# A hybrid decoder step on one core: ten projection pieces per layer are issued ahead of other steps

## What was changed

Ten fillers per layer stand ahead of other mixer steps; no instruction is added or removed.

| taken from ahead of | put ahead of | pieces |
|---|---|---|
| `a_sq 0` (28 to 25) | `a_rows` (11 to 14) | 3 |
| `b_lora 0` (53 to 52) and `b_kk` (21 to 20) | `lev_y 1 1` and `lev_y 1 2` (each 1 to 2) | 2 |
| `b_fin 1` (13 to 12), after it | `lev_y 2 1` (1 to 2) | 1 |
| `c_nat 1` (8 to 4) | `c_nat 0` (0 to 4) | 4 |

Everything between a giver and a taker stands at another place by as many pieces. Of the last row, the four pieces are a `g_sum`, a `g_diff` and the two halves of one gate product (`half w_g 6 1` and `w_g 6 1`). A `seed`, a `g_sum` and the two halves of product 5 stay between `c_nat 0` and `c_nat 1`.

```diff
-FILL = [25, 0, 11, 0, 1, 28, 0, 1, 2, 2, 17, 0, 0, 8, 6, 1, 4, 23, 0, 4, 0, 3, 16, 4, 0, 1, 0, 2, 4, 0, 0, 3, 0, 3, 0,
-        3, 0, 0, 0, 2, 1, 3, 0, 5, 0, 2, 3, 1, 2, 0, 8, 0, 0, 0, 3, 0, 1, 1, 5, 2, 0, 0, 5, 1, 0, 0, 7, 0, 53, 7, 21,
-        2, 10, 0, 4, 0, 0, 2, 2, 0, 5, 0, 0, 2, 3, 0, 5, 1, 0, 1, 1, 0, 0, 3, 0, 1, 0, 3, 0, 0, 0, 0, 3, 0, 2, 0, 0,
+FILL = [25, 0, 14, 0, 1, 25, 0, 1, 2, 2, 17, 0, 0, 8, 6, 1, 4, 23, 0, 4, 0, 3, 16, 4, 0, 1, 0, 2, 4, 0, 0, 3, 0, 3, 0,
+        3, 0, 0, 0, 2, 1, 3, 0, 5, 0, 2, 3, 1, 2, 0, 8, 0, 0, 0, 3, 0, 1, 1, 5, 2, 0, 0, 5, 1, 0, 0, 7, 0, 52, 7, 20,
+        2, 10, 0, 4, 0, 0, 2, 2, 0, 5, 0, 0, 2, 3, 0, 5, 2, 0, 1, 2, 0, 0, 3, 0, 1, 0, 3, 0, 0, 0, 0, 3, 0, 2, 0, 0,
         0, 1, 0, 0, 2, 0, 0, 0, 5, 0, 0, 0, 0, 2, 3, 0, 0, 0, 0, 5, 4, 0, 4, 0, 1, 0, 7, 1, 1, 0, 0, 0, 6, 1, 2, 0, 5,
-        0, 0, 2, 0, 5, 3, 1, 0, 1, 2, 0, 1, 2, 0, 0, 2, 2, 1, 0, 0, 0, 4, 0, 2, 1, 0, 0, 2, 0, 0, 2, 0, 0, 0, 5, 0, 0,
-        7, 0, 0, 1, 0, 0, 0, 0, 9, 0, 13, 1, 2, 1, 0, 6, 5, 0, 11, 0, 0, 0, 16, 14, 0, 0, 6, 1, 0, 0, 0, 8, 23, 3, 0,
+        0, 0, 2, 0, 5, 3, 2, 0, 1, 2, 0, 1, 2, 0, 0, 2, 2, 1, 0, 0, 0, 4, 0, 2, 1, 0, 0, 2, 0, 0, 2, 0, 0, 0, 5, 0, 0,
+        7, 0, 0, 1, 0, 0, 0, 0, 9, 0, 12, 1, 2, 1, 0, 6, 5, 0, 11, 0, 0, 0, 16, 14, 0, 0, 6, 1, 0, 0, 4, 4, 23, 3, 0,
         0, 11, 0, 0, 6, 3, 0, 1, 0, 1, 0, 4, 6, 3, 0, 6, 0, 4, 2, 3, 0, 9, 0, 3, 6, 0, 2, 19, 2, 10, 5, 2, 2]
```

## The program it belongs to

```python
def mixer_layer(x, ple, pos, past_k, past_v, dn_s, dn_buf, rw_s, rw_prev, lp):
    h = rmsnorm(x, lp['norm_g'])
    proj = h @ lp['w_in']
    ...
    # mixer a: gated DeltaNet, with the cumulated decay g_a
    g_a = -jnp.exp(lp['a_log'].astype(F32)) * jax.nn.softplus(alpha_raw.astype(F32) + lp['dt_bias'].astype(F32))
    o_a, dn_s_new = gated_delta_chunked(q_a, k_a, v_a, g_a, beta, dn_s)
    ...
    # mixer b: RWKV-7
    y_b, rw_s_new = rwkv7_scan(r_h, heads(logw), k_h, v_h, -kk, kk * a_h, rw_s)
    ...
    # mixer c: block-sparse attention on rotated keys
    k_c = rope_partial(rmsnorm(k_c.reshape(B, L, H_C, D_C), lp['kn_c']), pos)
    o_c = moba_attention(q_c, pos, k_all, v_all).reshape(B, L, W_BRANCH) * jax.nn.silu(z_c)
    o = jnp.stack([o_a, o_b, o_c], axis=2)
    up = jnp.einsum('blnc,ncd->blnd', o, lp['w_branch'])
    gates = jax.nn.sigmoid(gate_raw + lp['b_gate']).reshape(B, L, N_BRANCH, D_MODEL)
    x = x + jnp.sum(gates * up, axis=2) @ lp['w_out']
    x = x + jax.nn.sigmoid(x @ lp['w_pg'] + lp['b_pg']) * (ple @ lp['w_ple'])
```

## Baseline

| | |
|---|---|
| median of 3 runs | 1107.54 us |
| the profiled execution | 1107.79 us, span 1106.1 us |
| TensorE (PE) busy | 1085.6 us, 98% of the span |
| VectorE (DVE) busy | 713.9 us, 65% |
| ScalarE (ACT) busy | 335.7 us, 30% |
| GpSimd (POOL) busy | 218.5 us, 20% |
| chain that ended last | PE 93%, DVE 3%, ACT 2%, issue 1% |
| granted TensorE clock, mean | 0.996 |
| 28 filler matmuls in a row, from 59.61 us on | 6.95 us |

### Profiler output for the unedited kernel

One profiled execution on the slowest core, in us unless ns is written; L12 is line 12 of the kernel. 1 busy time (PEld: TensorE's weight loads), 2 busy tenths in 40 slices (PEclk: granted clock), 3 DMA queues, 4 the chain that ended last, 5 costly groups with the idle time before them and its releaser, 6 DMA issues.

```text
span 1106.1 us, 23124 instructions
## 1 busy us (share of the span) xinstructions
PE 1085.6 (98%) x8792; PEld 874.3 (79%) x8792; DVE 713.9 (65%) x1593; ACT 335.7 (30%) x777; POOL 218.5 (20%) x399
## 2 busy tenths in 40 slices
PE   7999999999999999999999999999999999999998
PEld 5778787767778788889977788777777777888997
DVE  4675637675675665767557674667766667665856
ACT  1243232331334244210323332234223432432013
POOL 0210502020140476000002123120201206730000
PEclk9999999999999999999999999999999999999999
DMA  8733037421342698453347322455124239774331
GB/s 269 228 115 120 22 100 227 127 83 40 70 136 63 173 252 245 135 162 126 115 136 207 116 82 60 133 193 120 55 79 116 65 111 231 227 207 143 126 115 43
DMA packets 161945, 148.59 MB, mean 134 GB/s; under 512 B 43176, under 2 KB 146190, under 8 KB 161644
## 3 DMA queue, kind: packets, MB, share of 16 engines
q1 hardware_dynamic: 152084, 127.01, 39.6%
q0 software_dynamic: 7200, 16.78, 5.2%
q10 hardware_dynamic: 2552, 3.32, 1.0%
HBM read 135.42 MB, written 11.07 MB: 132 GB/s over the span
## 4 chain that ended last, share of the span: by engine, by line
PE 93%; DVE 3%; ACT 2%; issue 1%; DMA 0%; SPq 0%; ACTq 0%; DVEq 0%
PE psum L1302 49%; PE psum L1343 10%; PE psum L1364 8%; PE psum L1230 4%; PE psum L1554 2%; PE psum L1571 2%; PE psum L1418 1%; PE psum L1429 1%; PE psum L1690 1%; PE psum L1948 1%; PE psum L1905 1%; PE psum L1774 1%; PE psum L1927 1%; PE psum L1581 1%; PE psum L1463 1%
## 5 line engine op out<-in xcount | busy, mean ns | idle before, releaser
L1302 PE MATMUL psum<-x_b,ring 128*128 128x288 f32 x928 | 244.3, 413 | 0.0
L1302 PE MATMUL psum<-x_a,ring 128*128 128x288 f32 x928 | 242.7, 411 | 0.0
L1302 PEld LDWEIGHTS psum<-x_b,ring 128*128 128x128 f32 x928 | 170.9, 191 | 48.9 <-issue 6.2
L1302 PEld LDWEIGHTS psum<-x_a,ring 128*128 128x128 f32 x928 | 170.1, 190 | 48.5 <-issue 6.1
L2033 ACT ACTIVATE arena<-psum 128x512 f32<-128x512 f32 (+9 forms) x149 | 60.8, 421 | 144.8 <-PE psum L1230 51.9
L1302 PE MATMUL psum<-z,ring 128*128 128x288 f32 (+1 forms) x384 | 82.8, 368 | 0.0
L3540 POOL DMA_DIRECT2D arena<-in_cache_k x128 | 70.5, 551 | 34.7 <-issue 29.3
L1302 PEld LDWEIGHTS psum<-z,ring 128*128 128x128 f32 x384 | 62.6, 190 | 13.2 <-issue 2.3
L2033 ACT ACTIVATE arena<-arena 128x256 f32<-128x256 f32 (+9 forms) x102 | 44.6, 465 | 62.9 <-DVE arena L3287 28.8
L3424 POOL TENSOR_TENSOR triangles<-triangles,consts 128x256 f32<-128x256 f32 x30 | 22.3, 742 | 198.7 <-DVE triangles L2945 145.8
L3414 POOL TENSOR_TENSOR arena<-conv_in,params 128x128 f32<-128x128 f32 x24 | 10.5, 439 | 221.3 <-DVE conv_in L2763 173.0
(11 more groups left out here) (482 smaller groups left out, 2054.7 us busy)
## 6 DMA issues: line engine op xcount, KB each, us to landing
ring<-in_w_in SPq DMA_DIRECT2D x72, 1024.0 KB, 5.4
ring<-in_w_branch SPq DMA_DIRECT2D x12, 1024.0 KB, 5.7
arena<-in_cache_k POOLq DMA_DIRECT2D x128, 64.0 KB, 5.3
arena<-in_cache_v SPq DMA_DIRECT2D x32, 256.0 KB, 5.7
ring<-in_w_out SPq DMA_DIRECT2D x8, 1024.0 KB, 5.0
ring<-in_w_pg SPq DMA_DIRECT2D x8, 1024.0 KB, 5.0
arena<-in_state_dn SPq DMA_DIRECT2D x8, 512.0 KB, 7.3
out_dn_sample<-arena POOLq DMA_DIRECT2D x8, 512.0 KB, 6.4
```

The lines of the kernel that those rows point to most:

```text
L1302: ins = mm(out[:, 0:n], lhs, rhs(k), start=k == 0, stop=k == k_tiles - 1)
```

## Expected

TensorE, busy for 98% of the span, was taken to bound the kernel. Decay waits -1.4, triangle levels -1.5 and keys' move +1.0 sum to -1.9 us: 1107.54 becomes 1105.7 us, range 1103.8 to 1107.6.

## Measured

The kernel now needs 3.4% more time.

The kernel after takes 1144.66 us, median of five runs (1143.9 to 1146.98), against 1107.54 us before: 37.1 us more, a ratio of 1.0344 (95% interval 1.0331 to 1.0356). It is slower by 3.4%, far outside the range that was forecast.

A forecast was written before the change was run, and what follows sets the result against it.

The forecast's parts named there:

- No work is added or removed, so the time can move only by TensorE's waits: Whole kernel: TensorE, busy for 98% of the span, bounds it, so only its waits can change the time.
- A filler matmul fills about 0.25 us: Size of a moved piece on TensorE: 28 took 6.95 us, so each was put at about 0.25 us.
- Three pieces ahead of the decay rows: Two waits for the cumulated decays, 1.4 us in total: three pieces fill 0.75 us per layer, so all 1.4 us go.
- Pieces at three waits of the triangle levels: Triangle levels: three waits per layer, about 0.3 us each, get a 0.25 us piece, giving about 1.5 us.
- The keys' move: Keys' and values' turns: 0.8 us off, but a new wait of about 0.9 us; 0.5 us longer per layer, 1.0 in both.
- The strongest way to the other side: Steps reached earlier after removed pieces wait for unmoved VectorE chains: 2.9 us gain returned, 1.0 us loss left, 1108.5 us.

## Looking back

### Why the prediction was wrong

The forecast was 1105.7 us, 1.9 us faster (1107.54 - 1.9 is 1105.6), in a range of 1103.8 to 1107.6 us, with a chance of 0.04 for slower. The kernel took 1144.66 us. **The main cause is that two silu steps of a gate were pulled ahead of norm steps that TensorE waits for.** One filler was moved ahead of a level of the second RWKV triangle and taken back 41 mixer steps later, and so every filler boundary in between moved forward by one piece. At two of these boundaries the piece was a silu step of the gate of mixer c (`z_silu 2 0`, `z_silu 2 1`), and it crossed such a norm step. VectorE works through its list in order, and so stood behind a projection block, a copy, a table load (1.28 us) and a tanh (0.68 us) on ScalarE before it did the norm. With these two steps moved alone, and no matmul, the kernel took 1132.37 us instead of 1107.18: 25.2 of the 37.1 us. With the triangle's piece moved alone it took 1136.97 us, and with that piece moved but the two steps left in place 1111.24 us.

**The step that failed** is the first one: a moved filler was taken for TensorE's work only, and what it carries on ScalarE and VectorE was put at nothing. The fillers were counted, and not read one by one, at each place that the change shifts.

Point by point:

- **"No work is added or removed, so the time can move only by TensorE's waits": wrong.** Of 36.9 us of span, 24.0 us are idle time and 12.9 us are busy time of the same 8792 matmul records. Behind a 4.14 us wait the granted clock was 0.67 and then 0.50 over about 8 us before it came back to 0.98. For the two silu steps alone 8.9 of 25.2 us are busy time.
- **A filler matmul fills about 0.25 us: wrong by a factor of two.** The 28 matmuls that were counted for this are records of the profile, and each piece is two of them: seven pieces ahead of a step are 14 records in 3.66 us. A piece fills about 0.5 us. With the size alone put right, the forecast would have been about 0.3 us faster still (six waits of 0.3 us at the levels, filled whole).
- **Three pieces ahead of the decay rows take away all 1.4 us of waiting there: wrong, and this is the same failure.** The first of the three is the end of a projection block, and its copy stands in ScalarE's list ahead of the exp and ln on which the decay scan depends. The wait became 5.4 us, and this move alone cost 5.7 us (1113.32 against 1107.61). With only that one piece moved the wait became 7.4 us and the kernel took 1118.58 us against 1107.18.
- **Pieces at three waits of the triangle levels in each layer take about 1.5 us off: right in the first RWKV triangle, wrong in sum.** The waits in front of the levels' first product fell from 2.1 to 1.0 us, and all four of the first RWKV triangle, 0.3 us each, are gone. But the piece in the second triangle also pulled a tanh over 2304 columns (2.12 us) ahead of the copy of a level's product, a new wait of 2.6 us in two layers. With the silu steps kept in place this move still lost 4.1 us.
- **The keys' move loses 1.0 us, because ScalarE's copies are no longer covered: right in sign and mechanism.** Alone it cost 1.1 us (1108.75 against 1107.61), with an interval of 0.1 to 2.1 us. The wait of 0.8 us for the rotated keys is gone, and the wait for the copies is 0.80 us in each layer against the 0.9 us forecast. A further wait of 0.73 us for ScalarE ahead of the gate product, in one layer, was not in the sum, so that the close agreement of the totals is partly luck.
- **The strongest way to the other side, that steps reached earlier behind the removed pieces wait for chains that did not move, 1108.5 us: it happened, but it is small.** At the two steps of mixer b that lost pieces ahead of them (`b_lora`, the low-rank products, and `b_kk`, the sums of the keys' squares) TensorE now waits 1.7 us in two layers, for ScalarE and not for VectorE. The large waits came the other way: the chains of VectorE and ScalarE did move, since the list is common to all engines.

The Trainium skill ("PSUM — Partial Sum Buffer", section "Engine vs sequencer instructions") states that the queues of ScalarE, VectorE and GpSimdE are strictly first in, first out. The traces agree: after the change the norm on line 3245 ran at 348.74 us, behind the silu on line 2575, though VectorE had been idle for 3.07 us before; in the kernel before it ran at 340.30 us, ahead of the silu. This rule with the order of the fillers would have named the two norm steps beforehand.

### What to carry to other kernels

When a list of steps is shared by all engines, moving one entry by a count shifts every boundary between giver and taker: go through those boundaries and note which entries carry work of another engine, and whose dependent step they cross. Extra work put ahead of a wait shortens it only if it leaves the queues of the engines that end the wait alone; the end of a block, with its copy out of PSUM, does not. If TensorE sets the time and comes to stand still for some microseconds, add what its clock loses afterwards; behind four waits of about 4 us this was about half as much again as the waits (8.9 us busy on 16.2 us of waits).

### What was not expected of the hardware

The clock did not fall behind every wait. In the whole change TensorE waited 2.94 us for the decay scan in layer 0 and the granted clock stayed at 1.00 behind it; in layer 1 it waited 2.50 us and the clock was 0.60 in the four microseconds that hold the end of that wait. With the same three pieces moved alone the waits were the same, 2.95 and 2.50 us, and it was the other way round: 0.71 behind the first and 1.00 behind the second. Behind all four waits of about 4 us of the whole change it fell. With the block's end alone ahead of the decay rows, the waits were 3.91 and 3.47 us and the clock fell behind both. These are the windows of layer 1 in that kernel: the stretch, its length, the busy time (and instructions) of PE, PEld, DVE, ACT and POOL, then the granted clock, the DMA share and GB/s:

```profile
588.00:592.00 4.00, 2.92 (x13) 1.94 (x11) 0.11 (x1) 0.93 (x4) 0.85 (x2) 1.00 0.02 1
592.00:596.00 4.00, 1.61 (x5) 1.34 (x6) 2.67 (x9) 1.80 (x2) 0.00 (x0) 0.71 1.02 306
596.00:600.00 4.00, 4.00 (x9) 2.82 (x9) 3.89 (x10) 0.00 (x0) 0.00 (x0) 0.50 1.16 291
600.00:604.00 4.00, 4.00 (x17) 3.04 (x16) 2.69 (x5) 1.64 (x3) 0.00 (x0) 0.93 0.76 189
```

Nine matmul records start in the stretch at 0.50, against 17 in the next one at 0.93. This is how a single piece issued two steps early came to cost 11.4 us in two layers, while its waits grew by 6.0 us (7.4 against 1.4). Waits of 2.5 and 2.9 us were each followed by a lower clock in one kernel and not in the other. So the length of the wait alone does not decide it there, and what decides it stays open.
